# Seven gate tile buffers, four Bex copies on VectorE, earlier norm rows and late scan states on VectorE in a hybrid S5 and attention layer

## The diff under test

`NCA` is 4, `NG` 20 and `ZAL` the table of `zal` buffers as before. The z_b tiles get seven buffers instead of three. VectorE copies four of the 16 `Bex` tiles (9, 11, 13, 15) instead of the eight odd ones, ScalarE the other twelve. The loads of the norm rows and the rotary table are queued after the second weight block instead of after the fifth. From step 88 on, GpSimd makes only the states at the ends of pairs; the states between, and the copies to `SX`, are made by VectorE in ten blocks of four steps (`late_states`), eight in the last head pair and two in the late ring. GpSimd issues six weight copies inside the scan instead of ahead of it. One z_b row is applied in the first half, the other three in the second, and the queue of SyncE loads in that order. Core of the diff:

```diff
+KD = 88
...
+BEXV = [9, 11, 13, 15]
...
-    M.NEWR = sb("NEWR", SCAN + 1536, [128, 8, 32, 2], F32)
+    M.NEWR = sb("NEWR", SCAN + 1536, [128, 16, 32, 2], F32)
+    M.EVP = sb("EVP", VA0 + 16384, [128, 4, 32, 2, 2], F32)
+    M.EVS = sb("EVS", TMP + 6656, [128, 4, 32, 2], F32)
...
-    M.szb = [sb("szb%d" % i, VA1 + 15232 + 1024 * i, [128, 512], BF16) for i in range(3)]
+    M.szb = [sb("szb%d" % i, a, [128, 512], BF16) for i, a in enumerate(
+        [VA1 + 15232 + 1024 * i for i in range(3)] + [P2_ + 4096 + 1024 * i for i in range(4)])]
...
     def freed(ring, m):
         kind, n = ring[m]
-        if kind in ("bex", "ut"):
+        if kind == "bex":
+            return (S("bexv"), BEXV.index(n) + 1) if n in BEXV else (S("bex"), n + 1 - sum(b < n for b in BEXV))
+        if kind == "ut":
             return S(kind + "v" if n % 2 else kind), n // 2 + 1
         return S(kind), sum(key[0] == kind for key in ring[:m + 1])
+    def szb_stored(q):
+        i = q % 7
+        return S("d_szb%d" % i if i < 3 else "d_x%d" % (i - 3)), (0 if i < 3 else 64) + 16 * (q // 7 + 1)
...
+            if blk == 1:
+                for k, nm in enumerate(("q_norm_w", "k_norm_w")):
+                    Y.dma_start(out=M.wqk[:, k, :], in_=dr[nm].unsqueeze(0).broadcast_to([128, 64])).then_inc(S("d_wqk"), 16)
+                for k, nm in enumerate(("q_norm_w", "k_norm_w")):
+                    for half in range(2):
+                        Y.dma_start(out=M.wrow[k:k + 1, 64 * half:64 * half + 64], in_=dr[nm].unsqueeze(0)).then_inc(S("d_wqk"), 16)
+                Y.dma_start(out=M.ropeb[:], in_=dr["c_rope"]).then_inc(S("d_wqk"), 16)
             if blk < 4:
                 load_x(5 + blk)
-        for blk, nm in enumerate(("q_norm_w", "k_norm_w")):
-            Y.dma_start(out=M.wqk[:, blk, :], in_=dr[nm].unsqueeze(0).broadcast_to([128, 64])).then_inc(S("d_wqk"), 16)
-        for blk, nm in enumerate(("q_norm_w", "k_norm_w")):
-            for half in range(2):
-                Y.dma_start(out=M.wrow[blk:blk + 1, 64 * half:64 * half + 64], in_=dr[nm].unsqueeze(0)).then_inc(S("d_wqk"), 16)
-        Y.dma_start(out=M.ropeb[:], in_=dr["c_rope"]).then_inc(S("d_rope"), 16)
...
         Y.dma_start(out=ut_d, in_=M.UT[:].rearrange("p g c -> p (g c)")).then_inc(S("d_ut"), 16)
         for q in range(16):
             Y.wait_ge(S("zb"), q + 1)
-            Y.dma_start(out=szb_d[q % 4, :, 512 * (q // 4):512 * (q // 4) + 512], in_=M.szb[q % 3][:]).then_inc(S("d_szb%d" % (q % 3)), 16)
+            Y.dma_start(out=szb_d[q % 4, :, 512 * (q // 4):512 * (q // 4) + 512], in_=M.szb[q % 7][:]).then_inc(szb_stored(q)[0], 16)
...
             elif n < 10:
                 Y.wait_ge(S("glu_sz"), n - 1)
             elif n == 10:
-                Y.wait_ge(S("conv"), 16)
+                Y.wait_ge(S("late_x"), 10)
             elif n == 14:
                 Y.wait_ge(S("y_mm"), 16)
             Y.dma_start(out=M.zal[ZAL[n]][:], in_=za_d[n]).then_inc(S("d_zal%d" % (n % 2) if n < 10 else "d_zall"), 16)
@@ -472,14 +485,18 @@
             if v:
                 Y.wait_ge(S("hbz"), v)
             Y.dma_start(out=M.szr[:], in_=szb_d[v]).then_inc(S("d_szr"), 16)
-        Y.dma_start(out=M.wps[:], in_=wps_d).then_inc(S("d_wps"), 16)
-        for n in range(2, 16):
+            if v == 0:
+                for n in range(2, 9):
+                    load_za(n)
+                Y.wait_ge(S("late_x"), 10)
+                Y.dma_start(out=M.wps[:], in_=wps_d).then_inc(S("d_wps"), 16)
+        for n in range(9, 16):
             load_za(n)
         for i in range(4):
             n = (0, 2, 1, 3)[i]
+            if i == 0:
+                Y.dma_start(out=M.wpa[:], in_=wpa_d).then_inc(S("d_wpa"), 16)
             Y.dma_start(out=M.wg[n][:], in_=wg_d[i]).then_inc(S("d_wg%d" % n), 16)
-            if i == 1:
-                Y.dma_start(out=M.wpa[:], in_=wpa_d).then_inc(S("d_wpa"), 16)
         Y.dma_start(out=M.wo[:], in_=wo_d).then_inc(S("d_wo"), 16)
...
         for n in range(16 - NCA):
             if n:
-                store_WA(2 + (n > 5), (n - 1) % 5) if n < 11 else w_in_cols(wza_d, 512, 512, "c_wa3")
+                if n % 2 == 1 and n < 10:
+                    store_WA(2, n // 2)
...
         def odd_states(b):
             G.tensor_copy(out=M.SX[:, :, :, 3 + 16 * b:18 + 16 * b:2],
-                          in_=M.NEWR[:].rearrange("p s g r -> p g r s")).then_inc(S("conv"), 1)
+                          in_=M.NEWR[:, 0:8].rearrange("p s g r -> p g r s")).then_inc(S("conv"), 1)
...
         prev = M.zst[:]
         for k in range(128):
-            if k == 10:
+            if k == 3:
+                w_in_cols(wza_d, 512, 512, "c_wa3")
+            if k in (7, 11, 15, 19, 23):
+                store_WA(3, (k - 7) // 4)
+            if k == 27:
                 rows(wglu_d, "w_glu", "c_late")
-            if k == 18:
+            if k == 32:
                 rows(wps_d, "w_proj_ssm", "c_late")
-            if k == 26:
+            if k == 37:
                 rows(wpa_d, "w_proj_attn", "c_late")
-            if k in (34, 42, 50, 58):
-                i = (k - 34) // 8
+            if k in (43, 50, 57, 64):
+                i = (k - 43) // 7
                 w_in_cols(wg_d[i], (4096, 5120, 4608, 5632)[i], 512, "c_late")
-            if k == 66:
+            if k == 71:
                 rows(wo_d, "w_out", "c_late")
             b, i = divmod(k, 8)
-            prd, tot, new = M.PRD[k % 2], M.SUM[k % 2], M.NEWR[:, i]
-            pre, toe, between = M.PRE[k % 2], M.SUE[k % 2], M.SX[:, :, :, 2 + 2 * k]
+            prd, tot, new = M.PRD[k % 2], M.SUM[k % 2], M.NEWR[:, i if k < KD else k % 16]
+            even = 0 < k <= KD
+            if even:
+                p = (k + k // KD) % 2
+                pre, toe, between = M.PRE[p], M.SUE[p], M.SX[:, :, :, 2 + 2 * k]
             both = prev.unsqueeze(2).broadcast_to([128, 32, 2, 2])
             if k:
                 G.wait_ge(S("scan_x"), k)
             gt(prd[:], M.M16[:], both, ALU.mult).then_inc(S("scan_p"), 1)
-            if k:
+            if even:
+                if k == KD:
+                    G.wait_ge(S("even_x"), KD - 1)
                 gt(pre[:], M.M8[:], both, ALU.mult).then_inc(S("even_p"), 1)
-            if i == 0 and b:
+            if i == 0 and b and k <= KD:
                 odd_states(b - 1)
             G.wait_ge(S("scan_p"), k + 1)
             gt(tot[:], prd[:, :, :, 0], M.SX[:, :, :, 3 + 2 * k], ALU.add).then_inc(S("scan_t"), 1)
...
+            if even:
                 G.wait_ge(S("even_p"), k)
                 gt(toe[:], pre[:, :, :, 0], between, ALU.add).then_inc(S("even_t"), 1)
             G.wait_ge(S("scan_t"), k + 1)
-            if i == 0 and b:
+            if i == 0 and b and k < KD:
                 G.wait_ge(S("conv"), b)
+            if k == KD + 1:
+                G.wait_ge(S("even_x"), KD)
+            elif k == KD + 8:
+                G.wait_ge(S("conv"), KD // 8)
+            elif k >= KD + 16 and k % 4 == 0:
+                G.wait_ge(S("late_x"), (k - KD - 16) // 4 + 1)
             gt(new, tot[:], prd[:, :, :, 1], ALU.add).then_inc(S("scan_x"), 1)
-            if k:
+            if even:
                 G.wait_ge(S("even_t"), k)
                 gt(between, toe[:], pre[:, :, :, 1], ALU.add).then_inc(S("even_x"), 1)
             prev = new
         G.wait_ge(S("scan_x"), 128)
-        odd_states(15)
...
                 ins.then_inc(S("b_tr"), 1)
             if LAG <= i < LAG + 16:
                 if i == LAG:
-                    T.wait_ge(S("lri"), 1)
-                    T.wait_ge(S("dt"), 1)
+                    T.wait_ge(S("lri"), 2)
                     T.wait_ge(S("bias"), 1)
                     T.wait_ge(S("braw"), 2)
-                    T.wait_ge(S("d_wqk"), 96)
+                    T.wait_ge(S("d_wqk"), 112)
                     T.transpose(ps[3][:, 0:2], M.wrow[:], identf[0:2, 0:2]).then_inc(S("w_tr"), 1)
                 T.wait_ge(S("x_evA"), i - LAG + 1)
...
                 blk, gb = n // 8, n % 8
                 if kind == "yf" and gb == 0:
-                    T.wait_ge(S("conv"), 12 if blk == 0 else 16)
-                    T.wait_ge(S("even_x"), 95 if blk == 0 else 127)
+                    T.wait_ge(S("conv"), KD // 8)
+                    T.wait_ge(S("even_x"), KD)
+                    T.wait_ge(S("late_x"), 2 if blk == 0 else 10)
...
@@ -1183,10 +1215,10 @@
                              func=AF.Copy).then_inc(S("ut"), 1)
             elif kind == "zb":
                 A.wait_ge(S("zb_mm"), n + 1)
-                if n >= 3:
-                    A.wait_ge(S("d_szb%d" % (n % 3)), 16 * (n // 3))
-                A.activation(out=M.szb[n % 3][:], in_=pt[:], func=AF.Silu).then_inc(S("zb"), 1)
-            elif kind == "bex" and n % 2 == 0:
+                if n >= 7:
+                    A.wait_ge(*szb_stored(n - 7))
+                A.activation(out=M.szb[n % 7][:], in_=pt[:], func=AF.Silu).then_inc(S("zb"), 1)
```

(58 more changed lines are left out.)

## The computation

```python
h = rms_norm(x, norm_w)
u_a, z_a, q, k, v, z_b, g = split(h @ w_in)     # 512, 512, 1536, 512, 512, 512, 2048 columns
q, k = rope(rms_norm(q, q_norm_w)), rope(rms_norm(k, k_norm_w))   # per head of 64
attn = merge of 3 banded patterns (window, dilation) = (128,1), (512,4), (2048,16), weighted by their sums
y_b  = (attn * silu(z_b)) @ w_proj_attn
y_s  = gelu(bidir_s5(u_a))                      # s[t] = A s[t-1] + B u[t], forward and backward
val, gate = split(y_s @ w_glu + b_glu)
y_a  = (val * sigmoid(gate) * silu(z_a)) @ w_proj_ssm
out  = x + (sigmoid(g_a) * y_a + sigmoid(g_b) * y_b) @ w_out
```

## The kernel as it stood

| what | us |
|---|---|
| time, median of 3 runs (lowest to highest) | 824.16 (823.65 to 832.64) |
| profiled execution, its own time | 834.73 |
| its span, slowest core | 833.3 (cores 809.0 to 833.3) |
| TensorE matmuls, busy | 702.1 (84%) |
| VectorE, ScalarE, GpSimd, busy | 503.9, 410.6, 472.8 |
| chain that ended last: TensorE, VectorE, ScalarE, DMA | 65%, 11%, 7%, 6% |

### One profiled run, no edit

One profiled execution on the slowest core, in us unless ns is written; L12 is line 12 of the kernel. 1 busy time (PEld: TensorE's weight loads), 2 busy tenths in 40 slices (PEclk: granted clock), 3 DMA queues, 4 the chain that ended last, 5 costly groups with the idle time before them and its releaser, 6 DMA issues.

```text
span 833.3 us, 18489 instructions; the slowest of 8 cores (809.0 to 833.3 us)
## 1 busy us (share of the span) xinstructions
PE 702.1 (84%) x5707; PEld 400.1 (48%) x5785; DVE 503.9 (60%) x885; ACT 410.6 (49%) x838; POOL 472.8 (57%) x935
## 2 busy tenths in 40 slices
PE   1536899688988798979978997799998998998986
PEld 1524566433645565545654555556443443444432
DVE  3469879868478769956984745473743432333432
ACT  4667665556458668846783456446420120220220
POOL 0199999775999999999999999700000000000000
PEclk9998999899889999979998999999999999999998
DMA  6949358897155557447513282446502402403204
GB/s 198 221 146 189 33 68 122 149 131 115 17 87 78 115 72 106 77 92 96 86 52 117 86 186 84 139 140 215 216 1 70 133 1 78 125 0 127 76 1 151
DMA packets 108663, 87.45 MB, mean 105 GB/s; under 512 B 78336, under 2 KB 93016, under 8 KB 106712
## 3 DMA queue, kind: packets, MB, share of 16 engines
q1 hardware_dynamic: 80088, 65.27, 29.2%
q0 software_dynamic: 25504, 16.52, 16.8%
q10 hardware_dynamic: 2976, 4.49, 1.6%
HBM read 83.66 MB, written 33.54 MB: 141 GB/s over the span
## 4 chain that ended last, share of the span: by engine, by line
PE 65%; DVE 11%; ACT 7%; issue 7%; DMA 6%; SPq 2%; ACTq 0%; DVEq 0%
PE ps L312 65%; ACT PT L1239 2%; DVE SC L1306 2%; DVE xnb L1312 2%; DMA szb_d<-szb 2%; DVE ps L1306 1%; DMA wrow<-k_norm_w 1%; SPq L364 1%; DMA szr<-szb_d 1%; DMA ldt<-ssm_log_dt 1%; DVE nst L1319 1%; ACT rden L1217 1%; ACT rden L1216 1%; DVE qbf L1306 1%; DMA out<-xres 1%
## 5 line engine op out<-in xcount | busy, mean ns | idle before, releaser
L312 PE MATMUL ps<-WA,xnT 128*128 128x512 bf16 (+1 forms) x987 | 155.2, 309 | 24.5 <-DVE qbf L1306 18.1
L312 PEld LDWEIGHTS ps<-WA,xnT 128*128 128x128 bf16 x1024 | 79.2, 101 | 92.6 <-issue 46.2
L312 PE MATMUL ps<-xnT,wg 128*128 128x512 bf16 x502 | 115.0, 379 | 0.6
L1299 ACT ACTIVATE sga<-ps,bias 128x512 f32<-128x512 f32 x32 | 22.0, 688 | 139.0 <-PE ps L312 138.8
L1239 ACT ACTIVATE PT<-ps 128x1024 bf16<-128x1024 f32 (+2 forms) x64 | 61.2, 957 | 36.6 <-PE ps L312 36.6
L312 PEld LDWEIGHTS ps<-xnT,wg 128*128 128x128 bf16 x512 | 50.0, 98 | 60.7 <-issue 0.5
L1306 DVE TENSOR_TENSOR PT<-PT,s_band 128x1024 bf16<-128x1024 bf16 (+2 forms) x64 | 53.8, 840 | 37.5 <-ACT PT L1239 37.0
L312 PE MATMUL ps<-wo,mixT 128*128 128x512 bf16 x252 | 60.5, 402 | 11.0 <-DVE mixT L1306 10.8
L510 POOL TENSOR_TENSOR SX<-SUE,PRE 128x64 bf16<-128x64 f32 x127 | 68.9, 542 | 0.5 <-POOL NEWR L510 0.5
L312 PE MATMUL ps<-QKT 64*128 64x128 bf16 (+3 forms) x624 | 49.7, 286 | 21.5 <-ACT PT L1239 16.1
L510 POOL TENSOR_TENSOR PRE<-M,NEWR 128x128 f32<-128x128 f32 x127 | 63.8, 503 | 0.0
(11 more groups left out here) (191 smaller groups left out, 1485.4 us busy)
## 6 DMA issues: line engine op xcount, KB each, us to landing
xin<-x SPq DMA_DIRECT2D x16, 512.0 KB, 10.4
xres<-x SPq DMA_DIRECT2D x16, 512.0 KB, 4.1
out<-xres SPq DMA_DIRECT2D x16, 512.0 KB, 4.9
VA<-vtok SPq DMA_DIRECT2D x64, 64.0 KB, 3.2
wg_d<-w_in POOLq DMA_DIRECT2D x4, 1024.0 KB, 11.3
za_d<-zas ACTq DMA_DIRECT2D x16, 256.0 KB, 2.2
zal<-za_d SPq DMA_DIRECT2D x16, 256.0 KB, 3.3
wg<-wg_d SPq DMA_DIRECT2D x4, 1024.0 KB, 13.7
```

The costliest lines, as they stand in the source:

```text
L312: return T.matmul(out, lhsT, rhs, start=start, stop=stop, skip_group_check=True)
L1299: A.activation(out=M.sga[n % 2][:], in_=pt[:], func=AF.Sigmoid, bias=M.bgate[:, k:k + 1]).then_inc(S(kind), 1)
```

## Forecast, written ahead of the run

The kernel was taken as bound by TensorE's stream, with only its waits in three stretches to win. The terms 4 + 9 + 3 + 6 - 4 gave 18 us, hence 806 us, range 795 to 819.

## Timing with the edit

Run time went down by 0.68%.

| | before | changed |
|---|---|---|
| time, median of 20 runs, us | 828.76 | 823.38 |
| ratio to before, 95% interval | | 0.9932 (0.9910 to 0.9955) |
| profiled execution, its own time, us | 834.73 | 817.29 |
| its span, slowest core, us | 833.3 | 816.2 |
| cores, us | 809.0 to 833.3 | 803.8 to 816.2 |

The change makes the kernel 0.7% faster, 5.6 us, not 18 us. Of the 17.1 us between the two profiled spans, 10.6 lie in the slowest cores alone: the median core goes from 819.4 to 812.9 us. So the stages are compared by medians over the eight cores of one execution: when a stage's first (or last) instruction on a given tile starts. The table has the differences of these medians, and its forecast column is a gain where the sign is minus.

What follows compares the result with a forecast made beforehand.

Steps and rivals of the forecast that it cites:

- Norm rows ahead in the queue: Start: moving the rows frees about 1.4 us of TensorE's wait, ScalarE's 6.19 us x tile wait shrinks; 4 us in all.
- Gate tile stores: State inputs: ScalarE stood 9.4 us for stores; seven buffers let it run four tiles further before waiting; 9 us gained.
- Bex copies: State inputs: TensorE's 4.7 us wait for the first Bex copy, behind VectorE's factor products, goes; 3 us gained.
- After attention: TensorE stood 4.7 us in each of two windows while VectorE loaded and applied four gate rows; 6 of 9.4 us gained.
- the scan would end before it is needed: GpSimd's scan, without three operations in each of the last 40 steps, ends before its states are needed.
- the 18 us taken off the 48: GpSimd's scan: some 48 us saved, less an estimated 18 us for weight copies moved in and latency laid bare.
- Late states between VectorE's masks: Ten blocks on VectorE, an estimated 2 us each, eight between the last masks; 4 us charged against the gain.
- The rival: Last head pair: late states wait for GpSimd, twenty masks slip, 37 us in all; kernel takes 845 us; slower given 0.05.

## Looking back

### Why the prediction was wrong

The direction was right, the size was not: 18 us were forecast and 5.6 came, and the 823.4 us measured lie outside the range of 795 to 819. The main cause is the start of the kernel, where a gain of 4 us was counted and 3.7 us were lost: the first projection starts at 54.9 us instead of 51.2. The store wait of the gate tiles, counted at 9 us and worth 3.1, is the second.

- **Norm rows ahead in the queue (counted: 4 us gained; came: 3.7 lost).** The step that failed is that ScalarE's wait for the next x tile would shrink, as its load no longer queues behind the norm rows, on top of 1.4 us for TensorE. It looked at what the moved loads free and not at what they push back. SyncE's queue is one line, and the seven small loads now stand ahead of three of the five weight blocks and of the x tiles between them. By the medians of the cores the last weight block is issued at 36.9 us instead of 34.0; VectorE stands idle 10.3 us instead of 7.2 ahead of two x tiles that it normalises before its casts, and on six cores 1.0 to 2.2 us more for the weight block itself; its casts of the weights end at 54.7 instead of 50.2 (with these loads alone put back: 32.6, 6.3, no wait for the block, 48.5). TensorE waits no less than before, for another thing: 4.7 to 6.2 us on the cores for norm rows and cast together, now 4.8 to 8.4 us for the cast alone. By the Trainium skill, "DMA: Bandwidth & Descriptors", section "Queues, rings and completion order", each of the DMA engines consumes its ring's descriptors in ring order, so what is queued ahead is taken first; the trace agrees in what it shows of the order, the issue of the last weight block 2.9 us later. With these loads alone put back behind the weight blocks, the first projection starts at 49.0 us and the kernel takes 817.5 us, 0.988 (0.9829 to 0.9931) of the kernel before, against 0.9932 (0.9910 to 0.9955) for the whole change. These intervals overlap, so the slowest core alone does not settle the size; the median core, as a median over runs, ends at 807.1 us with the loads put back and at 811.4 with the whole change.
- **Gate tile stores (counted: 9 us; came: 3.1).** The wait was real, but it was ScalarE's, and on the profiled core, the slowest: 9.4 us there, 3.8 to 10.2 on the others, four of them below 5.5. TensorE worked on through the PSUM ring meanwhile (on the profiled core it waited 2.2 us for these tiles, on two others 1.7 and 2.6), and the stage cannot fall under its 35.9 us of matmuls; before, the cores took 36.3 to 42.7. Nor are the seven buffers the only cause: with three of them and the rest of the change the stage took 36.1, because six weight copies had left that stretch and its transfers (DMA share 0.41 from 0.97 on core 6). With the copies back and seven buffers it took 35.9. For this stage either part does it alone; the other is insurance.
- **Bex copies (counted: 3 us; came: 4.7).** Every core waited 4.7 to 5.4 us for VectorE's first copy. This is the largest clear gain; done alone on the kernel before it measured 4.2 us (0.9949). Alone, it leaves 1.2 to 1.7 us of that wait; these went in the whole change, and came back when the six weight copies were put back ahead of the scan.
- **After attention (counted: 6 us; came: 1.9 by the medians, 3.9 as the median of each core's own gain).** That three of the z_b rows are better off in the second half was right: with all four in the first the kernel took 1.0063 of the time before. That the scan would end before it is needed was needed, but held only in the main. With all states left on GpSimd TensorE stood 3.9 to 12.2 us for the scan, and the kernel was no faster than before (1.0008). The scan got 21 us shorter, 307.6 from 328.8 (medians), and not 30: the 18 us taken off the 48 for moved copies and latency were an estimate that no run shows. On two cores VectorE still waited 3.5 and 4.5 us for late states towards the end of the last head pair, and there TensorE ran the output matmuls behind that wait at a granted clock of 0.50 to 0.54. Four of the kernels measured share this part. On 27 of their 32 profiled cores VectorE waited 1.0 us or less, and the part took 71.2 to 75.6 us but for one of 78.6; on the five where it waited 2.4 us or more it took 75.3 to 83.0. The kernel before took 77.3 to 81.2. So most of the 6 us were there where the states came in time; on three cores of the profiled execution the half clock took them back, on the slowest of them without such a wait, and why is not shown.
- **Late states between VectorE's masks (charged: 4 us; cost: about 1, and the waits just told).** A block took VectorE 2.5 to 2.7 us (two blocks on core 0), not the 2 us that were estimated. The last head pair took 65.5 to 65.8 us (mean of the cores) in the five kernels measured with these blocks and 64.2 to 64.8 in the three without. The rival, in which the blocks wait for GpSimd and 37 us of masks slip, came only in part: the two waits of 3.5 and 4.5 us.

The terms by stage, -3.7 + 4.7 + 3.1 + 1.9 and 0.5 for the rest, give 6.5 us for the median core, near the 5.6 timed on the slowest and 11.5 short of 18. The norm rows missed by 7.7, the gate tiles by 5.9 and the part after attention by 4.1; the larger Bex gain (1.7), the charge of 4 us that hardly fell due and the rest (0.5) give 6.2 back. These terms come from one execution of each kernel and are good to some 2 us each; the order of the first two misses does not hang on that.

### What to carry to other kernels

A load moved ahead in a queue is paid for by all that it overtakes: ask first whether the overtaken transfer is the next wait. Read a wait's price from the engine that bounds the stage and from all cores, as the profiled core is the slowest one and its waits are among the largest. Two parts that cure the same wait add nothing to each other in that stage, and a part that lets one engine ask sooner is worth only what the next producer can deliver. Read the granted clock of each core behind a wait as well: with all states left on GpSimd a wait of 3.9 us was followed by 8 us lost to half clock.

### What the runs showed of the hardware

With all states on GpSimd, TensorE was busy 2.8 to 10.6 of 15 us from 520 to 535 us, and was then granted half its clock (0.50, the 1.2 GHz level) for the whole of the next 15 us on all eight cores, though busy 15.0 of them. The output matmuls took 0.31 instead of 0.22 us each, and those of the second half 23.9 us (core 0) against 15.7 in the changed kernel at a clock of 1.00 (core 2), so the wait of 3.9 us on core 0 was followed by 8 us lost to the clock. The Trainium skill, "TensorE: Matmul & The Clock Gate", section "What's actually happening", says that the gate is set by how busy the array has been recently; the fall behind a wait agrees, but 15 us busy throughout did not bring the clock back here. With the z_b rows in the first half the clock fell too, to between 0.50 and 0.71 in 5 us of that stretch on every core, but TensorE took up work again with the wider matmuls of the gated linear unit (128x512 instead of 64x128 and 128x128). Seven cores had 0.95 to 1.00 over the next 15 us; the eighth had reached 1.00 as well, and fell to 0.50 within the output matmuls that followed. At 1.00 the same output matmuls kept the clock elsewhere, as on core 2 of the changed kernel, so which of the two levels they run at differs, and why is not shown.
